# A table of rows turned by VectorE in squares, and its pair fetched apart

## Chip, core and metric

One core of a Trainium2 chip runs one inference step of a small backbone. The core has five engines with instruction queues of their own: TensorE (PE, with its weight loads as PEld), VectorE (DVE), ScalarE (ACT), GpSimd (POOL) and SyncE (SP). SyncE and ScalarE issue plain DMAs, GpSimd issues gathers whose row numbers stand in SBUF; sixteen DMA engines move the bytes of all of them. The metric is the device time of one execution in microseconds.

## What is computed

Two trunk layers work on 384 tokens (128 of context, 256 latent; three tiles of 128) of 1024 features. A layer projects, mixes by attention, an RWKV-7 scan and a short convolution, projects back and normalizes; then comes the expert part, on which this case turns:

```python
q = (xt @ wq).reshape(PEER_CHUNK, PEER_HEADS, 2, PEER_HALF)
sc = jnp.einsum('thpd,hpnd->thpn', q, subkeys)
...                       # per head the best 16 of 16384 experts: e, and softmax weights g
act = jax.nn.gelu(jnp.einsum('thkd,td->thk', u_tab[e], xt))
return jnp.einsum('thk,thkd->td', g * act, v_tab[e])
```

Each token reads 8 x 16 = 128 rows of `u_tab` and the 128 rows of `v_tab` with the same numbers, 4 KB each. Inside a tile slot k of all 128 tokens is handled at once, so a layer has 3 x 128 = 384 slots, and a slot needs 128 rows of u and 128 rows of v.

## The kernel before

The stages of a layer run one after the other, with a barrier between: `project` (20 blocks of the input projection), `attention`, `rwkv`, `output`, `scoring` (the router's products and the top 16 of each half), `experts`, `finish`. Layer 0 has `begin` ahead of it.

The host lays u out transposed: 128 blocks per layer, in each of which a partition is a feature within a group of 128 and the columns are 8 groups of features by 128 experts. A gather needs rows, so the stages from `project` to `scoring` also prepare a table `uv_rows` in device memory, in which an expert's row of u (4 KB) and its row of v (4 KB) stand side by side. This is the work on rows, one block m at a time:

- `rows_load` (L267): ScalarE's queue loads a block of u into one of `ROWS_IN` = 4 buffers;
- `rows_pe` (L293): TensorE turns it in eight transposes of 128x128 into two PSUM banks;
- `rows_act` (L308): ScalarE copies the two banks (L318) into one of `ROWS_OUT` = 3 buffers, loads the block four ahead, and copies v's block from device memory to device memory (`rows_join`, L277); the turned block is stored as 128 rows of 4 KB at the next call (`rows_store`, L289).

How many blocks are worked on at which place is set by numbers (`IN_OPENING` to `IN_Q`, L36): 32 in `project`, 20 in `attention`, 52 in `rwkv`, of which two at each of ten levels of a triangular inverse and eight in each of two later groups of products, 8 in `output`, 16 in `scoring`. In a level TensorE multiplies (L1297), ScalarE copies, TensorE multiplies twice (L1309), VectorE adds (L1140) and masks for the next level (L1114).

In `experts` GpSimd issues one gather per slot (L1711): 128 rows of 8 KB into one of `BUFS` = 9 buffers. VectorE multiplies the u half with the tokens (`h_tok`) and sums along the row, one fused product of 128x1024 per slot (L1744). ScalarE applies the gelu and writes a diagonal matrix of the weights (L1844), and TensorE adds the diagonal times the v half into PSUM (L1875). A buffer is free again when TensorE is through with it (`slot_done`), and the gather nine slots later waits for that. In layer 0's expert stage SyncE also loads weights of the next layer (w_ada, 1 MB each).

The core of the gather's loop is this:

```python
if n >= BUFS:
    pool.wait_ge(S["slot_done"], n - BUFS + 1)
nc.gpsimd.indirect_dma_start(buffer_of(n)[:, :], None, uv_rows, ...).then_inc(c.landed[landing(n)], 16)
```

## Time and profile before

| | us |
|---|---|
| time, median of 3 runs | 3663.37 (3656.47 to 3664.37) |
| span of the profiled execution | 3659.7 |
| stages of layer 0 ahead of the experts, `project` to `scoring` | 104.2 to 816.1 |
| expert stage of layer 0 | 816.1 to 1875.3 |
| stages of layer 1 ahead of the experts | 1919.5 to 2621.5 |
| expert stage of layer 1 | 2621.5 to 3631.8 |

The profiled span lies 3.7 us under the median. Windows are in microseconds from the span's start. The views used are the busy time by stage, the groups of instructions by source line, the timeline, the waits of one engine, and the DMA queues and issues of a window: q0 is GpSimd's queue, q1 SyncE's, q10 ScalarE's; a queue's row has packets, MB, and the time of its packets as a share of sixteen engines. PEclk is the granted clock of TensorE as a share of full speed.

### The profile page before, as it was taken

How to read it: one execution, taken by the hardware profiler on the slowest of the kernel's cores; microseconds unless marked ns; L12 is line 12 of the kernel's file. 1: busy time of each engine (PE TensorE's matmuls, PEld its weight loads, DVE VectorE, ACT ScalarE, POOL GpSimd, SP SyncE). 2: the span in 40 equal slices, each digit the busy share in tenths (PEclk: the TensorE clock that was granted, in tenths of full speed). 3: DMA queues.
4: the chain of work that ended last, by engine and by line, in shares of the span. 5: the costliest groups of instructions: out<-in, count | busy, mean ns of one | idle time of the engine just before them, and what ended most of it. 6: DMA issues, size and time to landing. Idle time of an engine off the chain costs nothing. (4 is left out here: it accounts for less than half of the span.)

```text
span 3659.7 us, 36145 instructions
## 1 busy us (share of the span) xinstructions
PE 2720.4 (74%) x12342; PEld 1681.9 (46%) x12342; DVE 1902.7 (52%) x4344; ACT 939.2 (26%) x2400; POOL 893.4 (24%) x810
## 2 busy tenths in 40 slices
PE   4787887784777888888757778867567777777775
PEld 2685786781223333333227758867522222222222
DVE  1223755488754444445551345545886555554555
ACT  1435433331111111111123454333211111111111
POOL 0010000003444444444410100000044444444441
PEclk7897898897999999999979879988789999999998
DMA  8998799787999999999979979996599999999995
GB/s 352 364 370 324 263 359 342 273 308 324 420 420 416 419 417 418 419 410 419 420 280 404 343 272 322 336 372 254 190 415 420 419 420 415 418 418 415 420 418 244
DMA packets 249735, 1340.75 MB, mean 366 GB/s; under 512 B 31178, under 2 KB 33738, under 8 KB 139218
## 3 DMA queue, kind: packets, MB, share of 16 engines
q0 software_dynamic: 110592, 805.36, 53.3%
q10 hardware_dynamic: 112192, 409.09, 30.3%
q1 hardware_dynamic: 26772, 123.99, 8.8%
q8 instruction: 103, 1.69, 0.2%
q14 instruction: 76, 0.62, 0.0%
HBM read 1195.69 MB, written 276.86 MB: 402 GB/s over the span
## 5 line engine op out<-in xcount | busy, mean ns | idle before, releaser
L1875 PE MATMUL acc<-exp_uv,exp_diag 128*128 128x512 f32 x3072 | 1437.8, 614 | 552.8 <-ACT exp_diag L1844 552.7
L1744 DVE CUSTOM_DVE_ANT_0 exp_uv<-exp_uv,h_tok 128x1024 f32<-128x1024 f32 x768 | 940.5, 1226 | 906.9 <-DMA exp_uv<-uv_rows,exp_eid 904.7
L1711 POOL DMA_INDIRECT exp_uv<-uv_rows,exp_eid x768 | 854.9, 1113 | 2088.9 <-PE acc L1875 1092.6
L1875 PEld LDWEIGHTS acc<-exp_uv,exp_diag 128*128 128x128 f32 x3072 | 569.0, 194 | 1409.6 <-issue 1409.0
L1853 ACT ACTIVATE exp_gel<-exp_dot 128x2 f32<-128x2 f32 x384 | 78.0, 203 | 1622.8 <-DVE exp_dot L1744 1622.8
L318 ACT COPY rows<-rows_bank 128x512 f32<-128x512 f32 x512 | 276.8, 589 | 453.8 <-PE rows_bank L303 274.4
L303 PE MATMUL rows_bank<-ident,rows 128*128 128x128 f32 x2048 | 296.5, 292 | 100.4 <-ACT rows L318 94.6
L303 PEld LDWEIGHTS rows_bank<-ident,rows 128*128 128x128 f32 x2048 | 247.2, 150 | 140.8 <-issue 135.1
L1844 ACT ACTIVATE exp_diag<-ident,exp_w 128x128 f32<-128x128 f32 x768 | 259.9, 385 | 0.3 <-issue 0.2
L567 PE MATMUL project_bank<-project_hs,project_ws 128*128 128x384 f32 x960 | 189.4, 355 | 23.6 <-DVE project_hs L555 23.6
L567 PEld LDWEIGHTS project_bank<-project_hs,project_ws 128*128 128x128 f32 x960 | 177.7, 201 | 24.4 <-DVE project_hs L555 24.4
L567 PE MATMUL score_bank<-score_xs,score_ws 128*128 128x384 f32 x768 | 144.4, 343 | 5.9 <-DVE score_xs L555 5.9
L567 PEld LDWEIGHTS score_bank<-score_xs,score_ws 128*128 128x128 f32 x768 | 135.0, 192 | 6.4 <-DVE score_xs L555 6.4
L498 DVE COPY pT<-project_bank 128x384 f32<-128x384 f32 x20 | 11.2, 558 | 209.5 <-PE project_bank L567 209.5
L670 POOL TENSOR_TENSOR att_conv_z<-pT 128x768 f32<-128x768 f32 x2 | 3.6, 1818 | 462.3 <-POOLq L104 462.3
L1485 PE MATMUL output_bank<-output_ws,output_hs 128*128 128x256 f32 x576 | 80.0, 300 | 35.8 <-DVE output_hs L555 35.8
L1485 PEld LDWEIGHTS output_bank<-output_ws,output_hs 128*128 128x128 f32 x576 | 76.4, 207 | 37.0 <-issue 37.0
L163 PE MATMUL exp_bank<-ring,cond_silu 128*2 128x256 f32 x384 | 86.8, 379 | 0.0
L1297 PE MATMUL rwkv_bank<-rwkv_Dm,rwkv_Ak 128*128 128x128 f32 x480 | 63.8, 295 | 13.4 <-DVE rwkv_Ak L1114 13.4
L1140 DVE TENSOR_TENSOR rwkv_Dm<-rwkv_Dm,rwkv_bank 128x384 f32<-128x384 f32 x64 | 35.1, 548 | 69.5 <-PE rwkv_bank L1309 69.5
L1297 PEld LDWEIGHTS rwkv_bank<-rwkv_Dm,rwkv_Ak 128*128 128x128 f32 x480 | 61.5, 210 | 14.6 <-DVE rwkv_Ak L1114 14.6
L1309 PE MATMUL rwkv_bank<-rwkv_DT,rwkv_Ym 128*128 128x128 f32 x480 | 64.7, 275 | 0.0
(295 smaller groups left out, 2483.8 us busy)
## 6 DMA issues: line engine op xcount, KB each, us to landing
rows<-in_u ACTq DMA_DIRECT2D x256, 512.0 KB, 8.4
uv_rows<-in_v ACTq DMA_DIRECT2D x256, 512.0 KB, 9.2
uv_rows<-rows ACTq DMA_DIRECT2D x256, 512.0 KB, 8.3
ring<-in_w_ada SPq DMA_DIRECT2D x48, 1024.0 KB, 8.9
ring<-in_w_in SPq DMA_DIRECT2D x20, 1024.0 KB, 8.7
ring<-in_wq SPq DMA_DIRECT2D x16, 1024.0 KB, 8.1
exp_uv<-uv_rows,exp_eid POOLq DMA_INDIRECT x768, 11.5
ring<-in_w_out SPq DMA_DIRECT2D x8, 1024.0 KB, 13.6
```

The source lines that it names most:

```text
L163: ins = c.nc.tensor.matmul(out, c.silu[:, k, :], w[:, k, :], start=False, stop=(k == KD - 1))
L303: ins = c.nc.tensor.transpose(r.bank[q][:, k * P:(k + 1) * P], r.came_in[:, m % ROWS_IN, f * P:(f + 1) * P], c.ident[:, :])
L318: c.nc.scalar.copy(r.turned[:, m % ROWS_OUT, 512 * q:512 * q + 512], r.bank[q][:, :]).then_inc(c.rows_free[q], 1)
L567: ins = c.nc.tensor.matmul(s.bank[b][:, 0:TOK], w[:, a, n % 2, k, :], hs[:, v, k, :], start=(k == 0 and i == 0), stop=(k == KD - 1 and i = ...
L1297: ins = mm(bank[b][:, tile_cols(t)], Ak[:, g, hh, t, :], Dm[:, g, hh, t, :], start=True, stop=True)
L1309: ins = mm(bank[b][:, tile_cols(t)], *((Dt, Yt) if name == "invX" else (Yt, Dt)), start=True, stop=True)
L1485: ins = nc.tensor.matmul(bank[b][:, 0:NW], hs[:, v, k, t * P:(t + 1) * P], w[:, a, k, :], start=(k == 0 and i == 0), stop=(k == KD - 1 and ...
L1711: nc.gpsimd.indirect_dma_start(buffer_of(n)[:, :], None, uv_rows, bass.IndirectOffsetOnAxis(eid[:, t, k:k + 1], 0)).then_inc(c.landed[land ...
L1744: V.tensor_tensor_reduce(buffer_of(n)[:, 0:D], buffer_of(n)[:, 0:D], h_tok[:, t, :], 1.0, 0.0, ALU.mult, ALU.add, dot[:, j % 8, n % G:n % ...
L1844: nc.scalar.activation(diag[:, n % DIAGS, :], c.ident[:, :], ACT.Identity, scale=w[:, j % 8, n % G:n % G + 1]).then_inc(S["diag_done"], 1)
L1853: nc.scalar.activation(gel[:, j % 8, :], dot[:, j % 8, :], ACT.Gelu_apprx_tanh).then_inc(S["gelu_done"], 1)
L1875: ins = nc.tensor.matmul(acc[2 * t + h][:, :], diag[:, n % DIAGS, :], buffer_of(n)[:, D + 512 * h:D + 512 * h + 512], start=(k == 0), stop ...
```

## The change

v is no longer copied. A slot has two gathers: u's rows from `u_rows`, which holds u alone, and v's rows from the input itself. u goes to 8 buffers of 4 KB a partition, v to 10; v's gather for a slot is issued three slots after u's (`V_LAG`). A u buffer is free when VectorE has read it (`dots`), a v buffer when TensorE has (`slot_done`).

The blocks of u are turned by VectorE in one instruction per block, which turns squares of 32x32 (L287). A square's rows lie in 32 partitions, so a turned block holds pieces of 256 features per partition, and features stand in another order within a row; ScalarE writes `h_tok` in that same order in `scoring`. A turned block is stored by SyncE in four DMAs of 32 partitions with runs of 1 KB, and the next load follows on SyncE's queue. TensorE and ScalarE have nothing to do with rows any more, and two PSUM banks are not used. The numbers of blocks are 30 in `project`, 20 in `attention`, 62 in `rwkv` (six at the Gram products, four at each of ten levels, eight in each of two groups), 8 in `output`, and the last 8 in `scoring` ahead of the router's work.

```diff
-BUFS = 9
-IN_OPENING, IN_KEYS, IN_SCORES, IN_VALUES, IN_GRAMS, IN_LEVEL, IN_CHUNKS, IN_SCAN, IN_OUT, IN_Q = 2, 2, 2, 1, 1, 2, 2, 1, 1, 1
-BLOCKS_WITH_TWO = 12
+U_BUFS, V_BUFS, V_LAG = 8, 10, 3
+TURN_PROJECT, TURN_OPENING, TURN_SCORES, TURN_VALUES = 3, 2, 2, 1
+TURN_GRAMS, TURN_LEVEL, TURN_CHUNKS, TURN_OUT = 1, 4, 8, 4
...
-    c.uv_rows = nc.dram_tensor("uv_rows", [DEPTH * NK // 2, P, 2, 2, D], F32, kind="Internal").ap()
+    c.u_rows = nc.dram_tensor("u_rows", [DEPTH * NK // 2, P, 2, D], F32, kind="Internal").ap()
...
+def rows_turn(c, dve, count):
     r = c.rows
+    for m in range(r.by_dve, min(r.by_dve + count, r.end)):
+        dve.wait_ge(c.rows_came[m % ROWS_IN], 16 * (m // ROWS_IN + 1))
+        if m >= ROWS_OUT:
+            dve.wait_ge(c.rows_kept[m % ROWS_OUT], 16 * QUADS * (m // ROWS_OUT))
+        out = r.turned[:, m % ROWS_OUT, :].rearrange("p (e k n) -> p k e n", e=QUADS, k=KD)
+        came = r.came_in[:, m % ROWS_IN, :].rearrange("p (k e n) -> p k e n", e=QUADS, k=KD)
+        c.nc.vector.transpose(out, came).then_inc(c.rows_turned, 1)
+    r.by_dve = min(r.by_dve + count, r.end)
+
+def rows_move(c, sp, count):
     r = c.rows
+    for m in range(r.by_sp, min(r.by_sp + count, r.end)):
+        sp.wait_ge(c.rows_turned, m + 1)
+        turned = r.turned[:, m % ROWS_OUT, :].rearrange("p (e n) -> p e n", e=QUADS)
+        kept = c.u_rows[m // 2, :, m % 2, :].rearrange("(e i) (q n) -> q i e n", e=QUADS, q=QUADS)
+        for q in range(QUADS):
+            sp.dma_start(kept[q], turned[q * SQUARE:(q + 1) * SQUARE]).then_inc(c.rows_kept[m % ROWS_OUT], 16)
         if m + ROWS_IN < r.end:
+            rows_load(c, sp, m + ROWS_IN)
...
+                for n in range(TILES * ST + V_LAG):
+                    if n < TILES * ST:
+                        if n % ST == 0:
+                            pool.wait_ge(S["routed"], 2 * (n // ST) + 1)
+                        if n >= U_BUFS:
+                            pool.wait_ge(S["dots"], n - U_BUFS + 1)
+                        fetch(u_rows, u_of(n), n, u_landing(n)[0])
+                    late_n = n - V_LAG
+                    if late_n >= 0:
+                        if late_n >= V_BUFS:
+                            pool.wait_ge(S["slot_done"], late_n - V_BUFS + 1)
+                        fetch(v_rows, v_of(late_n), late_n, v_landing(late_n)[0])
```

GpSimd's queue at the start of layer 0's expert stage, before (`exp_uv` are the nine buffers, `exp_eid` the row numbers):

```order
L944 MEMSET rwkv_s_init 128x512
L945 MEMSET rwkv_BK_tok 128x3072
L918 UNCONDITIONAL_BRANCH
L1703 UNCONDITIONAL_BRANCH
L1711 DMA exp_uv<-uv_rows,exp_eid 128x2048 x384
L1701 UNCONDITIONAL_BRANCH
```

And now (`exp_u_in` and `exp_v_in` are the buffers of u and v, `in_v` is the input):

```order
L926 MEMSET rwkv_s_init 128x512
L927 MEMSET rwkv_BK_tok 128x3072
L898 UNCONDITIONAL_BRANCH
L1678 UNCONDITIONAL_BRANCH
L1682 DMA exp_u_in<-u_rows,exp_eid 128x1024 x4
L1682 DMA exp_v_in<-in_v,exp_eid 128x1024
L1682 DMA exp_u_in<-u_rows,exp_eid 128x1024
```

Where 384 gathers stood there are now 768, of half the row length, in turn from two tables.

VectorE's queue from the last mask of the last full level of `rwkv` to the products after the inverse, before (`rwkv_DT` is the inverse, `rwkv_ET` what follows it):

```order
L1140 TENSOR_TENSOR rwkv_Dm<-rwkv_Dm,rwkv_bank 128x384
L1140 TENSOR_TENSOR rwkv_DT<-rwkv_DT,rwkv_bank 128x384
L1114 TENSOR_TENSOR rwkv_Ak<-ring,rwkv_level_mask 128x384
L1140 TENSOR_TENSOR rwkv_DT<-rwkv_DT,rwkv_bank 128x384 x4
L1150 TENSOR_TENSOR rwkv_ET<-rwkv_bank,rwkv_headones 128x256
L1152 TENSOR_TENSOR rwkv_ET<-rwkv_ET,ident 128x256
```

The same place now:

```order
L1117 TENSOR_TENSOR rwkv_Dm<-rwkv_Dm,rwkv_bank 128x384
L1117 TENSOR_TENSOR rwkv_DT<-rwkv_DT,rwkv_bank 128x384
L1090 TENSOR_TENSOR rwkv_Ak<-ring,rwkv_level_mask 128x384
L287 STREAM_TRANSPOSE rows<-rows 128x8x4x32 x4
L1117 TENSOR_TENSOR rwkv_DT<-rwkv_DT,rwkv_bank 128x384 x4
L287 STREAM_TRANSPOSE rows<-rows 128x8x4x32 x8
L1128 TENSOR_TENSOR rwkv_ET<-rwkv_bank,rwkv_headones 128x256
L1130 TENSOR_TENSOR rwkv_ET<-rwkv_ET,ident 128x256
```

Four turns stand ahead of each level's additions (the other levels read alike), and eight ahead of the products after the inverse.

## Rows read from the trace of the kernel before

**Rows 1.** Busy time by stage: window, length, engines, clock granted, DMA share, GB/s.

```profile
core 0: us, PE busy (x) PEld busy (x) DVE busy (x) ACT busy (x) POOL busy (x), PEclk, DMA share, GB/s
104.20:256.40 152.20, 121.75 (x736) 117.87 (x736) 31.81 (x23) 60.20 (x87) 0.00 (x0) 0.92 0.98 379
256.40:355.00 98.60, 71.10 (x421) 58.60 (x421) 39.28 (x94) 45.45 (x117) 15.99 (x17) 0.74 0.89 313
355.00:631.00 276.00, 224.19 (x1766) 198.56 (x1766) 157.20 (x319) 111.54 (x235) 3.13 (x2) 0.91 0.88 322
...
816.10:1875.30 1059.20, 818.71 (x2000) 322.10 (x2000) 569.62 (x1229) 167.86 (x609) 436.06 (x384) 0.96 0.98 404
...
2621.50:3631.80 1010.30, 716.92 (x1536) 281.52 (x1536) 569.09 (x1227) 159.87 (x585) 418.84 (x384) 0.96 0.98 403
```

**Rows 2.** Groups by line: operation, count | busy us, mean ns | idle before.

```profile
L1744 DVE CUSTOM_DVE_ANT_0 exp_uv<-exp_uv,h_tok 128x1024 f32<-128x1024 f32 x768 | 940.5, 1226 | 906.9 <-DMA exp_uv<-uv_rows,exp_eid 904.7
L1711 POOL DMA_INDIRECT exp_uv<-uv_rows,exp_eid x768 | 854.9, 1113 | 2088.9 <-PE acc L1875 1092.6 <-DVE exp_eid L1819 973.9 <-issue 22.4
...
L1218 DVE RECIPROCAL pT<-pT 128x768 f32<-128x768 f32 x2 | 9.9, 4953 | 4.5 <-ACT pT L1029 4.5
```

**Rows 3.** DMA queues, then issues, in a steady expert stretch, 1100 to 1700 us.

```profile
q0 software_dynamic: 31415, 228.77, 92.4%
...
exp_uv<-uv_rows,exp_eid POOLq DMA_INDIRECT x219, 11.6
```

**Rows 4.** Timeline of GpSimd at the first fetches: start, us, instruction, idle before.

```profile
849.20 0.94 POOL L1711 DMA_INDIRECT exp_uv<-uv_rows,exp_eid  x1 [0.30 <-issue]
850.45 0.94 POOL L1711 DMA_INDIRECT exp_uv<-uv_rows,exp_eid  x1 [0.30 <-issue]
```

**Rows 5.** Timeline of VectorE and GpSimd around two fetches.

```profile
914.85 0.94 POOL L1711 DMA_INDIRECT exp_uv<-uv_rows,exp_eid  x1 [2.10 <-PE acc L1875]
914.95 1.22 DVE L1744 CUSTOM_DVE_ANT_0 exp_uv<-exp_uv,h_tok 128x1024 f32<-128x1024 f32 x1
...
916.10 1.22 DVE L1744 CUSTOM_DVE_ANT_0 exp_uv<-exp_uv,h_tok 128x1024 f32<-128x1024 f32 x1
916.57 1.57 POOL L1711 DMA_INDIRECT exp_uv<-uv_rows,exp_eid  x1 [0.78 <-PE acc L1875]
```

**Rows 6.** All fetches: ns min/median/max, first and last start.

```profile
L1711 POOL DMA_INDIRECT exp_uv<-uv_rows,exp_eid x768: 935/960/1989, 846.0 to 3610.4; - x192
```

**Rows 7.** DMA in the first project stage: queues, then issues with KB each.

```profile
q10 hardware_dynamic: 13314, 48.51, 82.0%
q1 hardware_dynamic: 2960, 9.13, 15.9%
...
uv_rows<-rows ACTq DMA_DIRECT2D x31, 512.0 KB, 9.4
ring<-in_w_in SPq DMA_DIRECT2D x6, 1024.0 KB, 9.0
```

**Rows 8.** Waits of VectorE in the first rwkv stage: us, times, longest.

```profile
DVE rwkv_Dm L1140 <- PE rwkv_bank L1309: 34.7, 8, 4.5
DVE rwkv_ET L1150 <- PE rwkv_bank L1346: 33.4, 2, 16.9
```

**Rows 9.** The same in the first attention stage.

```profile
DVE mixT L756 <- PE att_bank L812: 43.6, 12, 5.2
```

**Rows 10.** Row turns of TensorE alone, by stage: PE busy, PEld busy.

```profile
104.20:256.40 152.20, 35.14 (x256) 29.86 (x256) 0.92 0.98 379
256.40:355.00 98.60, 29.51 (x160) 23.53 (x160) 0.74 0.89 313
```

**Rows 11.** SyncE's issues, back to back.

```profile
104.97 0.42 SPq L620 DMA_DIRECT2D att_sinT<-in_sinT  x1
105.44 0.42 SPq L620 DMA_DIRECT2D att_rotate<-in_rotate  x1
```

**Rows 12.** Page, DMA issues: count, KB each, median us to landing.

```profile
x_between_blocks<-rows SPq DMA_DIRECT2D x3, 512.0 KB, 2.6
```

More of the change, by code:

```diff
@@ L260, in rows_buffers, with rows_load @@
     r.came_in, r.turned = r.whole[:, 0:ROWS_IN, :], r.whole[:, ROWS_IN:ROWS_IN + ROWS_OUT, :]
[L261 removed]
     r.first, r.end = l * NK, (l + 1) * NK
[L263 removed]
+    r.by_dve = r.by_sp = r.first
     c.rows = r
[L267 removed]
+def rows_load(c, eng, m):
     j = m % NK
[L270 removed]
+    eng.dma_start(c.rows.came_in[:, m % ROWS_IN, :], c.dram["u"][m // NK, j // 2, :, (j % 2) * D:(j % 2 + 1) * D]).then_inc(
@@ L328, in rows_end @@
+def rows_end(c, sp):
     for i in range(ROWS_OUT):
-        act.wait_ge(c.rows_kept[i], 16 * len(range(i, c.rows.end, ROWS_OUT)))
-    act.wait_ge(c.joined, 16 * c.rows.end)
+        sp.wait_ge(c.rows_kept[i], 16 * QUADS * len(range(i, c.rows.end, ROWS_OUT)))
 def begin(c):
@@ L531, in split_low, with refill @@
                               ALU.subtract).then_inc(s.named["w_low"], 1)
-def refill(c, s, sp, l, first, count):
-    for m in range(count):
+def refill(c, s, sp, l, first, count, start=0, most=N_ADA):
+    for m in range(start, min(start + most, count)):
         if l == DEPTH - 1 and first + m + SLOTS >= AT_ADA:
@@ L663, in _ @@
                 sp.dma_start(layer_row(dram["new_v"], l), pT[:, VB, 0:P]).then_inc(S["k_stored"], 16)
+                rows_move(c, sp, TURN_OPENING)
+                for what, t in order:
+                    rows_move(c, sp, TURN_SCORES if what == "scores" else 4 * TURN_VALUES)
                 sp.wait_ge(S["k_stored"], 32)
@@ L1657, in experts @@
         S = s.named
-        uv = [s.sb(f"uv{i}", [P, 2 * D]) for i in range(BUFS)]
+        u_in, v_in = s.sb("u_in", [P, U_BUFS, D]), s.sb("v_in", [P, V_BUFS, D])
         diag = s.sb("diag", [P, DIAGS, P])
@@ L1957, in build @@
                 with ExitStack() as rows:
[L1958 removed]
+                    rows_buffers(c, l, routed)
                     if l == 0:
```

153 lines of the change are left out of this document (52 added, 101 removed).

## The prediction

> **What bounds the kernel now.** I read the busy time by stage first. The two expert stages are 1059 and 1010 of the 3659.7 us, and in both the DMA engines are 98% busy [rows 1]; the stages ahead of them have them at 88 to 98%. So the expert stages are bound by transfers. The reader should see there that no compute engine is full: VectorE waits for landings, 904.7 us of it [rows 2], and the matmuls cost 716.92/384 = 1.87 us a slot (a slot is one expert row per token, 384 per layer) [rows 1]. GpSimd is the engine to look at next. It is busy 40%, but its idle time hides a pitch: two fetches that wait for nothing start 1.25 us apart, 0.94 of instruction and 0.30 of gap [rows 4].
>
> One slot costs the DMA 0.924 x 600/219 = 2.53 us [rows 3], and 384 of them 972. The first fetch starts at 846.0 [rows 6], 29.9 into the stage; with the same lead layer 1 has 980 us of fetching, so 8 us are its end. Layer 0 has 1029: 972, 8, and twenty weight loads of the same size (51).
>
> **The fetches, two a slot instead of one.** The bytes stay, the packets halve. The nearest row for 4 KB packets is the project stage: 95 transfers of 512 KB (32 loads, 32 copies of v, 31 stores) took 82.0% of 152.2 us, 1.31 each [rows 7]. A slot of two is 2.53 by bytes and 2.63 by that row; I take 2.63, so transfers alone give 0 to +38 us a layer.
>
> GpSimd now issues 768 fetches per layer. No row shows a fetch of 4 KB rows; each still has 128 rows, so I take the same issue cost. The floor is 2 x 1.25 = 2.50 us a slot, as much as the transfers. Above it stands a stall that is free today. The fetch at 914.85 took 0.94; VectorE's product began after it. The one at 916.57 began while a product ran (916.10 to 917.32) and took 1.57, until 0.82 after the product's end [rows 5]. The product is 1.226 us, one a slot [rows 2], so one of two fetches will often start inside it. All 768 fetches together have a mean of 1.113 [rows 2] against a least of 0.935 and a most of 1.989 [rows 6]. The slot is then 2 x (1.113 + 0.30) = 2.83 us. If the starts fell at random against the product, each would wait 1.226/T of the time for 0.61 on average: T = 2.50 + 2 x 0.61 x 1.226/T, so T = 3.0. The bounds are 2.63 (transfers last again, stalls hidden) and 3.0; I take 2.83, since it is measured with this same product beside it. What hides the stall today is that GpSimd has half its time free; at two fetches a slot that cover is gone, and deeper buffers can't give it back, as the issuing itself is late.
>
> At 2.83, layer 1 has 384 x 2.83 + 8 = 1095 instead of 980, **+115**. Layer 0 goes from 1029 to 1095, **+66**: its weight loads (51) fit into what the DMA has over (1087 - 1010 = 77). Together **+181**; at 2.63 it is +38 and +38 = +76, at 3.0 it is +131 and +180 = +311.
>
> The Trainium skill (SBUF — State Buffer, "Who interferes with whom") has VectorE and GpSimd share a port pair as an exclusive lock, which an operation with two SBUF inputs takes against GpSimd's reads; but it also says that a probe did not see such an operation stall a DMA, and infers that making descriptors needs the write side only. By that last sentence the slot would be the first rival's 2.63; the rows above show the stall, so the measurement decides here.
>
> **The stages ahead: what goes.** Per layer 128 copies of v go (1.31 us each), 1024 row transposes of TensorE and 256 copies of ScalarE. What is added: 128 turns on VectorE, and each row's store as four DMAs of 1 KB runs with its load, all on SyncE, at a pitch of 0.47 us [rows 11], 2.4 us a row. A turn of 128x1024: the nearest row is the product's 1.23, the far one the reciprocal, 4.95 for 768, so 6.6 [rows 2]; I take 1.23, because a turn moves as many elements and computes nothing. A store: by bytes 1.31. By packets: queue q1's 15.9% of 152.2 is 24.2 us; six weight loads at 2.53 leave 9.0 us for 2960 - 6 x 144 = 2096 packets of 1.4 KB on average, 69 ns each on one of 16 engines [rows 7]. 32 runs per engine are 2.2 us. A packet of 1 KB could cost as much as one of 4 KB (1.31/8 = 164 ns), then 5.3. I take 2.2. A row then costs the DMA 3.5 us instead of 3.9.
>
> The Trainium skill (VectorE: DVE Perf Modes, "The three transpose paths") gives 311 ns for a 128x128 turn in bf16; eight of them would be an estimate of 2.5 us per row instead of 1.23. With it a burst of four takes 5 us more, and the sum below about 100 more; no run here shows a turn.
>
> **Project** (30 turns, before 32): transfers bind before (98%) and after, 30 x 3.5 + 24 = 129 against 149: **-20**. By bytes alone 103; TensorE without its row turns needs 121.75 - 35.14 = 87 [rows 10]. SyncE's weight refills stand between its stores, one per three rows, and wait for VectorE; four weight slots are filled ahead, so nobody waits for that.
>
> **Attention** (20 turns): TensorE loses 29.5 us [rows 10]; VectorE's 12 waits for the values are 3.6 us each [rows 9] and cover a turn of 1.23. The transfers need 20 x 3.5 = 70, VectorE 39 + 25 = 64. Between 70 and 98.6 I take 80: **-18**.
>
> **rwkv** (62 turns): VectorE's waits for the level products are 34.7/8 = 4.3 us [rows 8], and four turns (4.9) are queued into each; behind them stand the additions for which TensorE waits. With three out-buffers the fourth turn needs the first one's store: 1.23, four issues of 0.47, 2.6 to land [rows 12], 5.7, plus its own 1.23 is 6.9. That is 2.6 over the wait, at ten levels +26; if the stores never bind, +6. The two groups of eight turns stand in a wait of 16.7 each [rows 8]; 3 x 1.23 + 5 x 3.5 = 21 is 4 over it, and TensorE loses more than that there, eight row turns of 35.14/32 = 1.1 us [rows 10]. Six more row turns go from the scan, -6: **+20**.
>
> **Output and scoring** have 8 turns each and lose TensorE and ScalarE work of the same size; I set them to 0. One layer is -18, two **-36**.
>
> **Sum.** 3659.7 + 181 - 36 = 3804.7; the median is 3.7 over the profiled span, so **3808**.
>
> **Rivals.** First, transfers stay last in the expert stages, because a fetch of half rows is issued faster or the product and the fetches fall into step: 3663 + 76 - 36 = **3703**. For it: 2.50 is under 2.63. Against it: any stall over 0.13 us a slot breaks it.
> Second, faster: the stages ahead fall to their transfers by bytes. Project to 103 (-46), attention to 70 (-29), rwkv -20 as TensorE's row blocks go and every turn fits into its wait; 95 a layer, 190, against +76: **3549**. It decides where a layer gains over 38 us ahead with slots of 2.63; against slots of 2.83 it needs over 90 on average. For it: the 98% in project. Against it: the fourth turn of a burst.
> Third, the new steps are dear: 1 KB packets at 164 ns make a row 6.6 us, 128 of them 845 us of transfers, with the 24 of project's other loads 869, where the stages ahead lasted 712 (104.2 to 816.1). That is +157 a layer or more: 3663 + 181 + 314, about **4160**. Turns of 6.6 us end there too. Against it: 69 ns is an average of such packets already.
>
> **How the numbers follow.** The forecast has 0.55, the first rival 0.20, the second 0.13, the third 0.12. The range reaches from half of the second rival, 3570, over the first to slots of 3.0 with nothing gained ahead, 3663 + 311 = 3974, and some of the third's near side, 4010. A difference under 0.2% is about what cannot be told from no change. Faster is the second rival and a fifth of the first: 0.17. Same 0.04, slower 0.79.
>
> **What would show it.** In the new profile: GpSimd's fetches 768 per layer, back to back with gaps of 0.30, mean about 1.1 us, GpSimd the releaser ahead of VectorE's products; DMA near 93% in layer 1's expert stage, which lasts about 1125. If DMA stays at 98% with GpSimd waiting for buffers, the first rival holds. Turns should take 1.2 us; in rwkv VectorE should wait for the stores of rows before the fourth turn. Project should be near 132. It is wrong if a fetch of half rows costs GpSimd clearly less than 0.94, or if stages ahead lose over 90 us a layer.

## The result, and the profile after

The changed kernel takes 3697.2 us in the median of four runs (3689.1 to 3711.9) against 3663.9 before (3656.5 to 3664.7): a ratio of 1.0103 [1.0086, 1.0121]. It is 1.0% slower, not the 4% of the forecast, and lies near the first rival's 3703. The profiled execution, the fastest of the four, spans 3687.0 us where that of before spans 3659.7.

Busy time by stage of the changed kernel, columns and stage borders as in [rows 1]: project, attention and rwkv of layer 0, then the two expert stages.

```profile
core 0: us, PE busy (x) PEld busy (x) DVE busy (x) ACT busy (x) POOL busy (x), PEclk, DMA share, GB/s
102.60:224.60 122.00, 87.53 (x480) 86.25 (x480) 66.98 (x53) 26.58 (x23) 0.00 (x0) 0.88 0.94 324
224.60:306.30 81.70, 47.60 (x261) 37.45 (x261) 60.02 (x114) 23.18 (x77) 15.98 (x17) 0.65 0.83 262
306.30:617.80 311.50, 214.39 (x1350) 187.01 (x1350) 226.79 (x381) 59.72 (x131) 3.14 (x2) 0.77 0.71 228
...
795.60:1891.60 1096.00, 859.88 (x2000) 314.35 (x2000) 569.58 (x1229) 168.76 (x609) 784.57 (x768) 0.95 0.99 390
2614.80:3659.00 1044.20, 758.83 (x1536) 263.07 (x1536) 569.04 (x1227) 159.87 (x585) 768.89 (x768) 0.97 0.99 390
```

Against [rows 1] the expert stages are 36.8 and 33.9 us longer (forecast 66 and 115), project is 30.2 shorter (20), attention 16.9 shorter (18), and rwkv 35.5 longer (20). From the start of project to the first expert stage there were 711.9 us and there are 693.0, and from the end of the first expert stage to the second 746.2 and now 723.2. So 18.9 and 23.0 are gained ahead, 70.7 lost with the experts, and begin is 1.6 shorter: 70.7 - 18.9 - 23.0 - 1.6 = 27.2, the difference of the spans but for 0.1 at the end.

GpSimd's fetches in a steady stretch of layer 1, 3000 to 3400 us (count | busy us, mean ns | idle before and its releasers), line L1682 of the changed kernel:

```profile
L1682 POOL DMA_INDIRECT exp_v_in<-in_v,exp_eid x156 | 160.2, 1027 | 47.6 <-issue 23.8 <-PE acc L1858 23.8
L1682 POOL DMA_INDIRECT exp_u_in<-u_rows,exp_eid x155 | 145.2, 937 | 47.2 <-issue 47.2
```

The DMA queue of the same stretch (packets, MB, share of 16 engines), and the median time of a fetch of u from issue to landing:

```profile
q0 software_dynamic: 44813, 163.18, 102.4%
...
exp_u_in<-u_rows,exp_eid POOLq DMA_INDIRECT x155, 7.9
```

A slot takes 400.2/155.5 = 2.57 us (busy and idle time of the two rows by their mean count). GpSimd's part is full: 0.937 + 1.027 + 2 x 0.30, and the 0.30 is its gap between any two issues [rows 4]. The queue is full too. Both limits stand within a few hundredths of a microsecond of each other; which is last, and why the stall of [rows 5] is down to 0.09 us in the fetch of v and to nothing in that of u, is what the first experiments ask. The timeline of GpSimd and VectorE there shows the pattern of a slot:

```profile
3001.25 0.94 POOL L1682 DMA_INDIRECT exp_u_in<-u_rows,exp_eid  x1 [0.30 <-issue]
3002.49 1.00 POOL L1682 DMA_INDIRECT exp_v_in<-in_v,exp_eid  x1 [0.31 <-PE acc L1858]
```
```profile
3001.46 1.22 DVE L1727 CUSTOM_DVE_ANT_0 exp_u_in<-exp_u_in,h_tok 128x1024 f32<-128x1024 f32 x1 [1.32 <-DMA exp_u_in<-u_rows,exp_eid]
```

The product begins when the issue of u has already begun, which costs that issue nothing (0.94), and its last 0.19 us lie over the start of v's issue, which ends 0.81 after the product: the stall of [rows 5], met at its very end.

In rwkv, VectorE meets its turns like this. First three of the changed kernel's burst of four turns ahead of one level, then the first of the eight turns ahead of the chunk products (the products behind the levels) and the instruction behind the last of them (start, us, instruction, idle before):

```profile
396.03 2.36 DVE L287 STREAM_TRANSPOSE rows<-rows 128x1024 f32<-128x1024 f32 x2
399.79 1.25 DVE L287 STREAM_TRANSPOSE rows<-rows 128x1024 f32<-128x1024 f32 x1 [1.40 <-DMA u_rows<-rows]
...
433.20 1.25 DVE L287 STREAM_TRANSPOSE rows<-rows 128x1024 f32<-128x1024 f32 x1 [1.59 <-DMA u_rows<-rows]
...
456.49 0.39 DVE L1128 TENSOR_TENSOR rwkv_ET<-rwkv_bank,rwkv_headones 128x256 f32<-128x256 f32 x1
```

A turn costs 1.2 us, as forecast. The third one of a burst waits for a store too, not only the fourth, and a level's period is 13.1 us (the next burst starts at 409.13). The eight turns take from 433.2 to 456.5, 23.3 us, and VectorE's product behind them starts at once.

Which part of rwkv lost what is seen by first and last starts of its products. The last matmuls of the levels and of the chunk products, first direction, before the change:

```profile
L1309 PE MATMUL rwkv_bank<-rwkv_DT,rwkv_Ym x120: 275/275/275, 416.4 to 459.7; 128*128 128x128 f32 x120
...
L1346 PE MATMUL rwkv_bank<-rwkv_v_tok,rwkv_BK_tok x24: 275/275/275, 476.2 to 483.3; 128*128 128x128 f32 x24
```

and the same in the changed kernel:

```profile
L1284 PE MATMUL rwkv_bank<-rwkv_DT,rwkv_Ym x120: 275/275/421, 373.9 to 426.1; 128*128 128x128 f32 x120
...
L1318 PE MATMUL rwkv_bank<-rwkv_v_tok,rwkv_BK_tok x24: 275/275/421, 448.9 to 457.5; 128*128 128x128 f32 x24
```

The levels went from 43.3 to 52.2 us (+8.9), the way from there to the end of the chunk products from 23.6 to 31.4 (+7.8), and what lies ahead of the levels from 61.4 (416.4 - 355.0) to 67.6 (+6.2). The second direction shows the first two again (+8.7 and +7.5).

These marks are TensorE's, and in the chunk products its clock fell as well. It had stood 5.7 us waiting for the last level's additions, and then worked at a granted clock of 0.50 from 433 to 450 us (1.2 GHz). The two stretches, before and now:

```profile
459.70:483.30 23.60, 21.69 (x182) 20.74 (x181) 6.86 (x21) 9.84 (x24) 0.00 (x0) 1.00 1.03 406
...
426.10:457.50 31.40, 25.70 (x135) 24.97 (x134) 15.00 (x17) 3.82 (x12) 0.00 (x0) 0.67 0.98 319
```

So TensorE and VectorE's eight turns end within a microsecond of each other, and +7.8 is not the turns' alone. By VectorE's first product behind the turns that way grew by more. Before, it started here, 17.3 us behind the levels' last matmul (459.7), on a wait for TensorE:

```profile
477.03 0.42 DVE L1150 TENSOR_TENSOR rwkv_ET<-rwkv_bank,rwkv_headones 128x256 f32<-128x256 f32 x1 [16.45 <-PE rwkv_bank L1346]
```

Now it starts 30.4 us behind it (426.1 to 456.49), and on no wait but its own queue.

### The profile page after: what moved, and what is told of

Read it like the earlier page. It is cut to its first block and busy times, and to the rows that moved or that the text cites. A ratio compares the mean times of both kernels' runs of the same rounds, so it can differ in the third digit from the quotient of the medians.

```text
span 3687.0 us, 32815 instructions
## 1 busy us (share of the span) xinstructions
PE 2644.4 (72%) x10294; PEld 1502.0 (41%) x10294; DVE 2189.8 (59%) x4600; ACT 674.5 (18%) x1888; POOL 1591.9 (43%) x1578
## 3 DMA queue, kind: packets, MB, share of 16 engines
q1 hardware_dynamic: 210516, 390.41, 31.4%
## 5 line engine op out<-in xcount | busy, mean ns | idle before, releaser
L1858 PE MATMUL acc<-exp_v_in,exp_diag 128*128 128x512 f32 x3072 | 1520.9, 626 | 541.9 <-ACT exp_diag L1827 499.8
L1727 DVE CUSTOM_DVE_ANT_0 exp_u_in<-exp_u_in,h_tok 128x1024 f32<-128x1024 f32 x768 | 940.4, 1225 | 977.3 <-DMA exp_u_in<-u_rows,exp_eid 975.7
L1682 POOL DMA_INDIRECT exp_u_in<-u_rows,exp_eid x768 | 758.5, 988 | 1293.6 <-DVE exp_eid L1802 1032.8
L1858 PEld LDWEIGHTS acc<-exp_v_in,exp_diag 128*128 128x128 f32 x3072 | 542.8, 194 | 1508.5 <-DMA exp_v_in<-in_v,exp_eid 950.4
L1682 POOL DMA_INDIRECT exp_v_in<-in_v,exp_eid x768 | 795.0, 1035 | 234.2 <-issue 167.1
L287 DVE STREAM_TRANSPOSE rows<-rows 128x1024 f32<-128x1024 f32 x256 | 312.4, 1234 | 261.9 <-DMA u_rows<-rows 242.3
L1272 PE MATMUL rwkv_bank<-rwkv_Dm,rwkv_Ak 128*128 128x128 f32 x480 | 78.3, 327 | 17.5 <-DVE rwkv_Ak L1090 17.3
L1284 PE MATMUL rwkv_bank<-rwkv_Ym,rwkv_DT 128*128 128x128 f32 x384 | 58.7, 293 | 42.7 <-DVE rwkv_Dm L1117 42.7
L992 ACT COPY rwkv_Ym<-rwkv_bank 128x384 f32<-128x384 f32 x80 | 38.3, 478 | 237.1 <-PE rwkv_bank L1272 237.1
L1284 PEld LDWEIGHTS rwkv_bank<-rwkv_Ym,rwkv_DT 128*128 128x128 f32 x384 | 51.9, 205 | 44.8 <-issue 44.8
```

Of the source, the lines that this page charges most:

```text
L287: c.nc.vector.transpose(out, came).then_inc(c.rows_turned, 1)
L992: nc.scalar.copy(Ym[:, g, hh, :, :], bank[b][:, 0:TOK].rearrange("p (t n) -> p t n", t=TILES)).then_inc(free[b], 1)
L1272: ins = mm(bank[b][:, tile_cols(t)], Ak[:, g, hh, t, :], Dm[:, g, hh, t, :], start=True, stop=True)
L1284: ins = mm(bank[b][:, tile_cols(t)], *((Dt, Yt) if name == "invX" else (Yt, Dt)), start=True, stop=True)
L1682: nc.gpsimd.indirect_dma_start(into, None, rows, bass.IndirectOffsetOnAxis(eid[:, t, k:k + 1], 0)).then_inc(landed, 16)
L1727: V.tensor_tensor_reduce(u_of(n), u_of(n), h_tok[:, t, :], 1.0, 0.0, ALU.mult, ALU.add, dot[:, j % 8, n % G:n % G + 1]).then_inc(S["dots"], 1)
```

## The experiments

Two questions were open: what paces an expert slot, and what made rwkv longer by twice the forecast. Then the two halves of the change were run apart, and what came out was put into kernels that should be better. A run without a count of runs was executed once. The changed kernel's own four times lie 23 us apart, so stage times carry the argument and not the totals of single runs.

### What paces a slot

**A short product.** VectorE's product over 64 columns instead of 1024, so that it stalls no issue.

```diff
-V.tensor_tensor_reduce(u_of(n), u_of(n), h_tok[:, t, :], ...
+V.tensor_tensor_reduce(u_of(n)[:, 0:64], u_of(n)[:, 0:64], h_tok[:, t, 0:64], ...
```

> The changed kernel, but VectorE's product covers only the first 64 of 1024 columns (most of the dot is left out), so that it hardly overlaps a fetch's issue any more. Theory A, transfers bind a slot (2 x 1.31 = 2.62 us): the expert stages stay at about 1096 and 1044 us, DMA share stays at 0.99, and GpSimd, with issues of 0.94 and gaps of 0.30, starts to wait for buffers. Theory B, GpSimd's issuing with its stalls binds (0.988 + 1.035 + 2 x 0.30 = 2.63): without stalls the slot falls to 2 x 1.235 = 2.47 or 2.50, so 45 to 60 us less in each expert stage.

Layer 1's expert stage (columns as above) and GpSimd's fetches, 3000 to 3400 us:

```profile
2604.20:3640.40 1036.20, 765.18 (x1536) 262.67 (x1536) 186.07 (x1227) 159.99 (x585) 732.90 (x768) 0.97 0.99 393
```
```profile
L1682 POOL DMA_INDIRECT exp_v_in<-in_v,exp_eid x158 | 148.1, 937 | 48.4 <-issue 46.9 <-PE acc L1858 1.5
L1682 POOL DMA_INDIRECT exp_u_in<-u_rows,exp_eid x157 | 147.1, 937 | 57.1 <-DVE exp_dot L1727 41.6 <-issue 15.6
```

All stalls are gone, both fetches have 937 ns, and yet a slot is still 400.7/157.5 = 2.54 us: GpSimd now waits for buffers (41.6 us behind exp_dot), and a fetch of u lands 19.9 us after its issue instead of 7.9. Layer 1's stage gains 8.0 us (layer 0's, 1086.4, 9.6), not 45 to 60, and that is hardly more than the same stages differ between executions: with expert code unchanged layer 1's and layer 0's took 1050.5 and 1111.0 us in the kernel with TensorE's turning below, 1048.5 and 1104.6 in the last one. Transfers are the limit that remains, 1% under what GpSimd takes with its small stall. So theory B's size is out. Theory A holds but for that 1%: in the changed kernel's stretch GpSimd waits for a buffer no longer than its own gap of 0.30, and its 2.57 are the last limit by 0.03.

**Half of v, long product.** The fetch of v takes 2 KB rows, so that transfers cannot be last.

```diff
-v_rows = dram["v"].rearrange("l a p (two n) -> (l a p two) n", two=2)
+v_rows = dram["v"].rearrange("l a p (four n) -> (l a p four) n", four=4)
-fetch(v_rows, v_of(late_n), late_n, ...)
+fetch(v_rows, v_of(late_n)[:, 0:512], late_n, ...)
```

> The changed kernel, but a fetch of v takes rows of 2 KB instead of 4 KB (half of the v row is left out, both matmuls of a slot take the same half), so that transfers need about 1.31 + 0.66 to 0.75 = 2.0 us a slot and can't bind. What remains is GpSimd's own pace with the product beside it. Theory A: product and fetches stay in step as in the changed kernel, 2.50 to 2.65 a slot, layer 1's expert stage 1000 to 1055 us. Theory B, which is the forecast's: a mean stall of 0.18 per fetch comes back as soon as transfers don't hold the pace, 2.83 a slot, layer 1's stage near 1125; at random starts 3.0, near 1190.

Layer 1's expert stage, GpSimd's fetches from 3000 to 3400 us, and one stall in the timeline (GpSimd, then VectorE):

```profile
2709.10:3869.40 1160.30, 790.18 (x1536) 293.64 (x1536) 569.83 (x1227) 159.95 (x585) 889.49 (x768) 0.92 0.80 264
```
```profile
L1682 POOL DMA_INDIRECT exp_u_in<-u_rows,exp_eid x137 | 179.1, 1307 | 41.7 <-issue 41.1 <-DVE exp_dot L1727 0.6
L1682 POOL DMA_INDIRECT exp_v_in<-in_v,exp_eid x136 | 138.4, 1018 | 41.5 <-issue 39.6 <-PE acc L1858 1.8
```
```profile
3198.71 1.79 POOL L1682 DMA_INDIRECT exp_v_in<-in_v,exp_eid  x1 [0.31 <-issue]
```
```profile
3198.45 1.22 DVE L1727 CUSTOM_DVE_ANT_0 exp_u_in<-exp_u_in,h_tok 128x1024 f32<-128x1024 f32 x1 [2.03 <-DMA exp_u_in<-u_rows,exp_eid]
```

A quarter of the bytes is gone, and the stage is 116 us **longer** (1160 against 1044); the whole takes 3900 us. A slot is 400.7/136.5 = 2.94 us, near the 3.0 that the prediction worked out for random starts, though not by its picture: there both fetches were stalled alike, here it is mostly that of u (1307 against 1018 ns). The fetch at 3198.71 began 0.26 after a product and took 1.79, until 0.83 after that product's end. So the stall is real and dear; it just isn't met while transfers set the pace. Theory A, that the two stay in step by themselves, falls: they do so only beside a full queue.

**Both edits.** No stall and no full queue.

```diff
-V.tensor_tensor_reduce(u_of(n), u_of(n), h_tok[:, t, :], ...
+V.tensor_tensor_reduce(u_of(n)[:, 0:64], u_of(n)[:, 0:64], h_tok[:, t, 0:64], ...
-fetch(v_rows, v_of(late_n), late_n, ...)
+fetch(v_rows, v_of(late_n)[:, 0:512], late_n, ...)
```

> Both edits of the two runs beside it: v rows of 2 KB and a product over 64 columns (most of the dot and half of v are left out). Nothing stalls an issue and transfers need 2.0 us: both theories expect GpSimd's bare pitch, 2 x (0.935 + 0.30) = 2.47 to 2.50 a slot, layer 1's expert stage 985 to 1000 us. A stage much shorter than that would say that the issue of a fetch depends on its bytes.

GpSimd's fetches, 3000 to 3400 us:

```profile
L1682 POOL DMA_INDIRECT exp_v_in<-in_v,exp_eid x161 | 153.0, 951 | 49.1 <-issue 34.8 <-PE acc L1858 14.0 <-DVE exp_dot L1727 0.3
L1682 POOL DMA_INDIRECT exp_u_in<-u_rows,exp_eid x160 | 150.0, 937 | 48.7 <-issue 48.4 <-DVE exp_dot L1727 0.3
```

400.8/160.5 = 2.50 us a slot, 0.94 or 0.95 for an issue whether its rows have 2 or 4 KB (and 8 KB before [rows 4]). This is GpSimd's floor, as forecast: issuing is paid by the fetch, not by its bytes. (Layer 1's expert stage took 1007.8 us, a little over the 985 to 1000 expected.) The three runs and the changed kernel make a square: with full transfers the long product costs 2.57 - 2.54 = 0.03 us a slot, without them 2.94 - 2.50 = 0.44.

The Trainium skill (SBUF — State Buffer, "Who interferes with whom") says that a VectorE operation with two SBUF inputs locks the shared port pair against GpSimd's reads, and infers from a probe that making descriptors isn't hit by it. Here it is: the same fetch of u has a mean of 1307 ns beside the long product and 937 beside the short one. These fetches read their row numbers from SBUF, so the first of the two sentences may cover them; no run here tells reading the numbers from making the descriptors.

Why the product stands where it does little harm can be followed in the landings. A fetch of u lands 7.9 us after its issue begins, three slots of 2.57 and 0.18, and so the product starts 0.2 into a later fetch's issue, as in the timeline. This is no chance of one run. Seven kernels below keep the long product and both 4 KB fetches, and from 3000 to 3400 us each has one fetch with a mean of 1024 to 1034 ns and the other with 936 or 937. In six of them it is u's that is the longer, and the landing differs by half a slot, two and a half slots and 0.17. The last kernel's:

```profile
exp_u_in<-u_rows,exp_eid POOLq DMA_INDIRECT x155, 6.6
```

The changed kernel's layer 1 doesn't begin so. From 2660 to 2760 us, where VectorE also has the router's work for the next tiles, both fetches are stalled:

```profile
L1682 POOL DMA_INDIRECT exp_u_in<-u_rows,exp_eid x35 | 40.5, 1157 | 10.7 <-issue 10.7
L1682 POOL DMA_INDIRECT exp_v_in<-in_v,exp_eid x34 | 39.7, 1167 | 10.4 <-issue 8.5 <-PE acc L1858 1.8
```

A slot is 101.3/34.5 = 2.94 us there, a fetch of u lands after 6.0, and the queue's share is 96.9%. From 2860 on the router's work is done, the share is over 102%, the landing 7.9 and the slot about 2.57. Half of v tells which of these matters: from 3000 to 3400 us it has no router's work either, but a share of 81.7% and landings of 5.3, and product and fetches are not in step. So they fall into step where the queue is full. How it holds them there is argued, as no run set the phase: a product that starts later stretches the issue it meets, the queue drains, and the next rows land earlier; one that starts earlier lets the queue fill.

### What made rwkv longer

For these runs a stage is taken from its first to its last instruction outside of shared helpers. For project that begins with the first copy of a result, some 14 us behind the border that [rows 1] counts from; attention and rwkv differ from [rows 1]'s count by 3 us at most. The changed kernel by that measure, project and rwkv of layer 0 (attention takes 81.3):

```profile
116.40:224.50 108.10, 81.41 (x456) 80.13 (x454) 59.08 (x48) 20.03 (x18) 0.00 (x0) 0.91 0.96 331
...
306.50:615.20 308.70, 214.39 (x1350) 187.01 (x1350) 226.60 (x380) 57.60 (x129) 3.14 (x2) 0.77 0.71 229
```

and its DMA queue in the levels, 380 to 445 us:

```profile
q1 hardware_dynamic: 14239, 20.75, 97.9%
```

**One store for a row block.**

```diff
-for q in range(QUADS):
-    sp.dma_start(kept[q], turned[q * SQUARE:(q + 1) * SQUARE])
+sp.dma_start(c.u_rows[m // 2, :, m % 2, :], r.turned[:, m % ROWS_OUT, :])
```

> The changed kernel, but SyncE stores a turned row block with one DMA of 128 runs of 4 KB instead of four DMAs of 1 KB runs (the rows of u land in the wrong order, which is what is left out). Theory A, SyncE's five issues a row, near 3 us, set the pace of a rwkv level (13 us for four rows): with two issues a row the levels fall back to about 10.5 us and the rwkv stage from 311 to 265 to 285 us; project, bound by bytes, falls by at most 30 x 0.9 = 27 from 122. Theory B, the turns in VectorE's queue and TensorE's lower granted clock (0.77 against 0.91) are what lengthens rwkv: the stage stays over 300.

Project and rwkv (attention takes 73.3), and the queue over 65 us of its levels (365 to 430):

```profile
121.70:215.70 94.00, 79.58 (x456) 78.61 (x454) 59.05 (x48) 20.06 (x18) 0.00 (x0) 0.95 0.94 370
...
289.80:577.20 287.40, 205.53 (x1350) 180.63 (x1350) 226.26 (x380) 57.67 (x129) 3.14 (x2) 0.78 0.67 249
```
```profile
q1 hardware_dynamic: 6635, 24.17, 98.1%
```

rwkv falls by 21.3 us, project by 14.1, attention by 8.0, and the whole is 3603.6. Coming in four pieces of 1 KB runs costs these three stages 43 us. rwkv's granted clock is 0.78 against 0.77, so these 21 us didn't come from the clock. Theory A's direction holds; its range for rwkv (265 to 285) is just missed.

**Four stores of whole rows.** This keeps the number of DMAs and their bytes and changes only the runs, from 1 KB to 4 KB.

```diff
-sp.dma_start(kept[q], turned[q * SQUARE:(q + 1) * SQUARE])
+part = slice(q * SQUARE, (q + 1) * SQUARE)
+sp.dma_start(c.u_rows[m // 2, part, m % 2, :], r.turned[part, m % ROWS_OUT, :])
```

> As the run with one store per row block, but SyncE again issues four DMAs a row, each of 32 whole rows of 4 KB (rows of u land in the wrong order, which is what is left out). Bytes and issues are those of the changed kernel, only the runs are 4 KB instead of 1 KB. Theory A, the number of SyncE's issues is the cost: rwkv near 311 us, project near 122, attention near 81 as in the changed kernel. Theory B, the 1 KB packets are the cost (in rwkv's levels the changed kernel moves 314 to 319 GB/s at a DMA share of 0.98 to 0.99): rwkv near 287, project near 95, attention near 73 as with one store.

rwkv, and the queue from 380 to 445 us:

```profile
300.90:603.60 302.70, 211.53 (x1350) 185.77 (x1350) 226.81 (x380) 57.60 (x129) 3.11 (x2) 0.77 0.67 233
```
```profile
q1 hardware_dynamic: 6863, 21.38, 93.4%
```

302.7: of the 21.3 us that one store brings, longer runs alone bring 6.0. Project came to 102.4, again 5.7 of 14.1, attention to 79.8, 1.5 of 8.0. The packets halve in number and the queue moves 21.4 MB instead of 20.8; with one store it moves 24.2. So it is mostly the cutting into four, as theory A has it. A cut changes two things at once, though: there are four DMAs for one, and each covers 32 partitions instead of 128; no run here tells these apart. And theory A says that SyncE's time to issue them is the cost, and this run can't tell that from a cost at the DMA engines.

**Two engines issue.** In rwkv SyncE issues two stores of a row, ScalarE the other two and the load.

```diff
-rows_move(c, sp, (N_LEVELS - 1) * TURN_LEVEL + TURN_CHUNKS)
+rows_move(c, sp, (N_LEVELS - 1) * TURN_LEVEL + TURN_CHUNKS, (0, 1), False)
...
+rows_move(c, act, TURN_LEVEL, (2, 3), both=True)
```

> The changed kernel, but in the rwkv stage the five DMAs of a row are issued by two engines: two stores by SyncE, two stores and the load by ScalarE, each on its own queue. Bytes, runs and number of DMAs are the same. Theory A, SyncE's issuing (5 x 0.5 to 0.6 us a row) sets the pace of a level: with at most three issues on one engine a row takes 1.6 us instead of 3.1, the levels fall to 10.4 us and rwkv from 311 to about 285 to 290. Theory B, the DMA engines themselves are full with these small DMAs (share 0.99 in the levels at 319 GB/s against 420 with one store of 4 KB runs): rwkv stays within 305 to 315.

rwkv, and the two queues from 380 to 445 us:

```profile
309.60:634.70 325.10, 209.52 (x1350) 183.16 (x1350) 227.44 (x380) 56.15 (x129) 3.14 (x2) 0.75 0.65 218
```
```profile
q10 hardware_dynamic: 8908, 16.33, 74.9%
q1 hardware_dynamic: 5393, 4.91, 24.6%
```

Not shorter, but 16 us longer, outside both ranges. The first direction's levels are as long as in the changed kernel, 52.8 us for 52.2 (377.0 to 429.8 by the same matmuls), and the two queues together take 99.5% of the DMA engines for 21.2 MB, about what one queue moved. SyncE's issuing is not the pace; the DMA engines are full with stores of 128 KB at 319 to 329 GB/s, where one store of 512 KB a row gives 24.17/65 = 372. The loss stands behind the levels, in ScalarE's queue. Its issues for eight rows now come ahead of its copies for the chunk products, and TensorE waits for these copies in both directions, which the changed kernel's does not:

```profile
PE rwkv_bank L1315 <- ACT ring L1004: 25.9, 2, 13.3
```

The way from the levels to the end of the chunk products takes 44.0 and 43.9 us for 31.4 and 31.5, and the rest of the stage wins some of it back. The Trainium skill (DMA: Bandwidth & Descriptors, "Issuing engines are not separate DMA queues") says that DMAs of all issuers run on the same sixteen engines and that a second issuer saves only sequencer time; this run agrees. What an engine does in the time that a small DMA costs more stays open.

**Three turns a level instead of four.**

```diff
-TURN_GRAMS, TURN_LEVEL, TURN_CHUNKS, TURN_OUT = 1, 4, 8, 4
+TURN_GRAMS, TURN_LEVEL, TURN_CHUNKS, TURN_OUT = 1, 3, 8, 4
```

> The changed kernel with three turns ahead of each rwkv level instead of four (ten rows a layer go to the scoring stage's end of the list). Theory A, a level is bound by its rows' transfers and stores (13 us for four at 3.2 each): three need 9.6 and the level falls to the 10.4 us it had before, so rwkv from 311 to about 285, and scoring rises by up to 10 x 3 = 30 from 107; sum between 3645 and 3705. Theory B, TensorE's lower granted clock or VectorE's queue keeps the levels long: rwkv stays over 300.

rwkv and scoring:

```profile
310.30:590.70 280.40, 206.44 (x1350) 179.53 (x1350) 214.78 (x370) 57.67 (x129) 3.14 (x2) 0.77 0.67 215
664.10:802.80 138.70, 86.98 (x504) 86.11 (x504) 102.32 (x413) 35.02 (x49) 0.00 (x0) 0.81 0.58 190
```

rwkv falls by 28.3 us, as theory A has it (it expected 26), with an unchanged clock of 0.77. The first direction's levels take 40.0 us for 52.2. The ten rows cost 31.9 in scoring, where they queue up in one burst (106.8 before this edit); the whole, 3710.4, is past the 3645 to 3705 expected. A row ahead of a level costs its 3 us of transfers wherever the stage waits for it.

### The halves of the change apart

**Fetches apart, turning as before.** The kernel before, with the changed kernel's expert stage and no copies of v.

```diff
-        rows_join(c, act, m)
-c.uv_rows[m // 2, :, m % 2, 0, :]
+c.u_rows[m // 2, :, m % 2, :]
```

> One part of the change alone: u and v rows fetched apart and no copies of v, but u turned by TensorE and ScalarE as before. Theory: the expert stages are those of the changed kernel, about 1096 and 1044 us (2.62 us a slot); the stages ahead lose 128 x 1.31 us of transfers per layer, worth most where the DMA engines were busiest, project from 152 to about 125 (TensorE's 121.75 then binds), attention from 98.6 to about 90, rwkv from 276 to 265 to 276 (DMA share 0.88 there). Sum: 3663 + 71 - 2 x (27 + 8 + 5) = about 3655. Rival: copies of v were free ahead, as TensorE's row turns set the pace there: 3663 + 71 = 3734.

3671.6 us (3661.6 to 3688.1, ten runs), a ratio of 1.0026 [1.0011, 1.0042]; the profiled execution, 3686.3, is a long one among them. Project, rwkv, and the expert stage of layer 1 (attention takes 92.4):

```profile
119.90:243.80 123.90, 109.84 (x712) 106.29 (x710) 23.92 (x18) 53.56 (x82) 0.00 (x0) 1.00 0.85 304
...
337.00:602.50 265.50, 219.28 (x1766) 196.29 (x1766) 156.88 (x318) 111.60 (x233) 3.13 (x2) 0.92 0.64 226
...
2607.70:3658.20 1050.50, 760.94 (x1536) 263.89 (x1536) 569.10 (x1227) 159.93 (x585) 776.95 (x768) 0.97 0.99 387
```

Attention came out 2 us from what the theory expected, and rwkv at the near end of its range. Project did not: the 125 expected count from border to border like the 152 of before, and so counted it takes 139.0 (105.2 to 244.2), 13 less than before instead of 27. The whole is 17 above the expected 3655. Without the copies project is mostly TensorE's (109.84 of 123.9, at a clock of 1.00), and the DMA share there is 0.85. Fetching apart costs at least what it costs in the changed kernel (in this long execution 1111.0 and 1050.5 us for 1096.0 and 1044.2), and what the copies took ahead does not quite pay for it.

**Turning by VectorE, one fetch as before.** The changed kernel, with the copies of v and the 8 KB fetch.

```diff
+        rows_join(c, sp, m)
...
-fetch(u_rows, u_of(n), n, u_landing(n)[0])
-fetch(v_rows, v_of(late_n), late_n, v_landing(late_n)[0])
+nc.gpsimd.indirect_dma_start(buffer_of(n)[:, :], None, uv_rows, ...
```

> The other part alone: u turned by VectorE with stores of 1 KB runs by SyncE, but v copied beside u and both fetched with one 8 KB row a slot as before; the copies are issued by SyncE behind a row's stores. Theory: the expert stages return to 1059 and 1010 us; a row costs the DMA 3.2 + 1.3 = 4.5 us, so project rises from 122 to about 160 and rwkv, bound by transfers in its levels, from 311 to about 360 to 380. Sum near 3697 - 71 + 2 x (38 + 60 + 15) = about 3850. Rival, copies hide in the idle stretches of the DMA engines: 3697 - 71 = 3626.

3827.9 us. rwkv, and the queue in its levels (421 to 480 us):

```profile
352.80:712.40 359.60, 220.89 (x1350) 193.90 (x1350) 227.66 (x380) 57.61 (x129) 3.13 (x2) 0.72 0.82 291
```
```profile
q1 hardware_dynamic: 11453, 21.04, 101.9%
```

The experts are back where they were [rows 1], at 1058.2 and 1008.7 us, and rwkv rises by 51 us more. The sum (3850) held within 22; project was expected at 160 and takes 152.9 from border to border. VectorE's turning needs the other half: with the copies still there the levels get 14 rows through a full queue in 59 us, 4.2 us a row. The other half doesn't need the turning: alone it takes 3671.6 us, less than the changed kernel.

### Kernels that should be better

**The 62 turns of rwkv spread out**, three ahead of a level, four at each of two places of the chunk products, ten in the scan and at the ends.

```diff
-TURN_GRAMS, TURN_LEVEL, TURN_CHUNKS, TURN_OUT = 1, 4, 8, 4
+TURN_GRAMS, TURN_LEVEL, TURN_CHUNKS, TURN_OUT = 1, 3, 4, 4
+TURN_KEYS, TURN_SCAN = 1, 1
...
                             grams(1, *GT[n])
+                            rows_turn(c, dve, TURN_SCAN)
...
-rows_move(c, sp, (N_LEVELS - 1) * TURN_LEVEL + TURN_CHUNKS)
+rows_move(c, sp, (N_LEVELS - 1) * TURN_LEVEL + 2 * TURN_CHUNKS + (len(GT) * TURN_SCAN if d == 0 else 0))
```

> The changed kernel with rwkv's 62 turns spread out: three ahead of a level instead of four, four instead of eight at each place of the chunk products (two places), and the rest where the DMA engines idle (two among the keys, one behind each of six scan steps of the first direction, two ahead of the last sums). Theory: each level fits its 3 x 3.1 us of transfers into 10.4 us of TensorE, as with three turns a level (rwkv 280 there), and the ten rows cost at most their 1.23 us of VectorE in the scan, so rwkv 275 to 290 and the whole 3697 - 2 x (21 to 36) = 3625 to 3655, under the kernel before. Rival: turns in the scan stand on VectorE's chain from step to step and cost their wait for a store too, 10 x 3 us: rwkv near 310, the whole near 3695.

3684.7 us, a ratio of 1.0068 [1.0045, 1.0092] to the kernel before: a miss. rwkv takes 301.6. One of VectorE's waits in it (us, times, longest):

```profile
DVE rwkv_Ak L1094 <- DMA out_new_state_T<-rwkv_Dm: 9.4, 1, 9.4
```

That is between the theory's 275 to 290 and the rival's 310. The waits for stores are down to 26.2 us, from 57.7 in the changed kernel, but one of 9.4 is new: the state that VectorE needs written out ahead of the second direction is stored by SyncE, and that store now stands behind six rows in SyncE's queue. The rest of the 21 us over the 280.4 with three turns a level is not taken apart.

**Each stage its better turning.** VectorE turns the 50 rows of project and attention, TensorE and ScalarE the other 78, writing the same permuted order; fetches apart.

```diff
+BY_DVE = 50
...
+turned = r.turned[:, m % ROWS_OUT, :].rearrange("p (q k n) -> p k q n", q=QUADS, k=KD)
-c.nc.scalar.copy(r.turned[:, m % ROWS_OUT, 512 * q:512 * q + 512], r.bank[q][:, :])
+c.nc.scalar.copy(turned[:, 4 * q:4 * q + 4], r.bank[q][:, :].rearrange("p (k q n) -> p k q n", k=4, q=QUADS))
```

> Each stage takes the turning that was shorter there: u and v rows fetched apart as in the changed kernel; the 50 rows of project and attention turned by VectorE and stored in 1 KB runs (project 108, attention 81 us), the other 78 by TensorE and ScalarE, with ScalarE's copies writing the same permuted order of features and one store of 4 KB runs a row (rwkv 265, output 66, scoring 111 and about 2 for two more rows). Theory: the stages keep these times, so a layer is 28 us shorter than with TensorE's turns throughout, and the whole 3672 - 56 = about 3616, 1.2% under the kernel before; the expert stages stay at 1096 and 1045. Rival: what was gained in project and attention came from rows that are turned and stored later, or the strided copies cost ScalarE more than plain ones: rwkv up by 20 or more and the whole near 3660.

3625.3 us (ten runs) against 3656.6 (twelve runs): a ratio of **0.9919 [0.9893, 0.9945]**, faster than both kernels. Project and rwkv (attention takes 79.8):

```profile
120.00:230.20 110.20, 82.02 (x456) 80.10 (x454) 59.14 (x48) 20.05 (x18) 0.00 (x0) 0.90 0.95 322
...
310.80:578.10 267.30, 224.13 (x1766) 199.25 (x1766) 156.98 (x318) 111.78 (x233) 3.14 (x2) 0.90 0.64 224
```

Each of these three stages keeps the time it had in the kernel that it is taken from, within 2.1 us. The expert stages, 1104.6 and 1048.5, are 8.6 and 4.3 longer than in the changed kernel's profile. So stage times of separate kernels could nearly be added up here: the sum (3616) missed by 9.

## Why the prediction was wrong in its size

**The slot, the step that failed.** The prediction took 2 x (1.113 + 0.30) = 2.83 us, with the mean issue of the kernel before, "since it is measured with this same product beside it". Measured are 2.57 in the steady stretch of layer 1. The mean of before belongs to a GpSimd that waits for a buffer ahead of each fetch and then starts wherever the product stands. It does not carry over to one that issues back to back. Beside a full queue product and fetches fall into step, and most of the stall goes. The bound of 2.63 that the prediction named, transfers last with stalls hidden, was nearly the right case, and its price of 1.31 a transfer was near (2.54 a slot without stalls is 1.27). With +36.8 and +33.9 measured against the rival's +38 and +38, this term alone is 181 - 70.7 = 110 of the 118 us between the span that was forecast, 3804.7, and the measured 3687.0. The stall itself was no error: with transfers out of the way the slot is 2.94, between the forecast's value and its bound of 3.0. What was missed is that the queue's pace decides whether it is met. The reason that the prediction gave against the rival, "any stall over 0.13 us a slot breaks it", was right and the stall came to 0.09.

**rwkv, mis-sized.** +35.5 instead of +20. The levels, counted at +26 over ten of them, are +17.6 over the eight periods between the marks (8.9 and 8.7), 2.2 a level for the forecast's 2.6. The way from the last marks to the end of the chunk products, which holds the last level and the eight turns, was set at nothing beyond that level and is +15.3 (7.8 and 7.5) by TensorE's marks. The prediction let the first three of eight turns go freely, but the buffers are still full from the last level and all eight pay a row's transfers, 23.3 us in a wait of 16.7 [rows 8]. What TensorE saves there doesn't shorten this way, as VectorE now ends it; TensorE itself gave back more than that at the lower granted clock, which the prediction didn't count at all: its products there take 25.4 us (432.1 to 457.5), where with four row turns among them they took 21.1 (462.2 to 483.3). The six turns among the first products were not priced either and stand in VectorE's own queue where it is busy 31.76 of 32 us (340 to 372); at 1.2 us each they are enough for the +6.2. The scan and what lies between the directions gained 3.5 (42.5 to 39.0) where -6 was set. These add up: 6.2 + 17.6 + 15.3 - 3.5 is 35.6, and the end of the stage is 0.1 shorter.

**Project and attention.** Project -30.2 against -20, attention -16.9 against -18. The row's price of 3.5 us on the DMA engines was a little high: in the levels they move 20.75 MB, 19.8 rows of load and store, in 65 us, 3.2 a row. In project TensorE is busy 87.5 of 122 us, so it does not bind there.

**Output and scoring**, set at nothing, gained the 7.3 that is left in layer 0 (18.9 - 30.2 - 16.9 + 35.5). The sum ahead of the experts, -18 a layer forecast and -18.9 measured in layer 0, came out right by luck: the errors of its terms cancel.

**A turn** at 1.23 us, taken from the product's row, is 1.23 in the trace (mean 1234 ns). The 2.5 us worked out with the Trainium skill (VectorE: DVE Perf Modes, "The three transpose paths") would have been twice too much.

**The rivals.** The first came nearly true, at 3697 for its 3703, and by the second of its two reasons: product and fetches fall into step, while a fetch of half rows is issued no faster (0.94). The sign given for it, GpSimd waiting for buffers, shows in layer 0 (1100 to 1700 us: 32.4 us of such waits, landings of 20.6) and not in layer 1. The second needed stages that fall to their bytes. With one store a row project comes to 109.1 from border to border for its 103 and attention to 73.3 for its 70, but rwkv stays at 287.4 for its 256; so the stores in four pieces are only a part of what stood against it. The third's 1 KB packets were not dear: longer runs alone bring 6 us in rwkv.

## What to carry to other kernels

A mean that holds a stall belongs to the schedule in which it was measured; ask what sets the phase of the two that collide, and price the term at both ends. Where two limits stand within a few per cent (2.50 and 2.54 here), lightening one of them can make the kernel slower. Price a move stage by stage: with fetches apart, VectorE's turning gains 27 us over TensorE's in project and attention and loses 43 in rwkv, where it also has 62 rows for 52, and taking each where it pays beat both kernels.
